# Requesting x^T of the next tile in the HGRN projections, and copying nineteen weight units in the first two tiles

## The diff under test

`wtile` takes units 8 to 26 out of the general pattern: even ones are cast and copied in tile 0, odd ones in tile 1 (before: one of them in tile 0, three in tile 1, ten in tile 2 and five in tile 3). The float32 loads go from 339 to 309; the number of copies stays 116. The four x^T requests of the next tile move from attention blocks 0, 4, 8 and 12 to h units 4, 7, 10 and 13, each behind the end of an HF projection. ScalarE's squares and VectorE's additions move three h units later, the last addition behind `decayed(t, 7)`.

```diff
@@ wtile
-            t_ = (0 if u >= 24 else 2, 2, 3, 2, 1, 2, 1 if u % 16 == 6 else 3, 3)[u % 8]
+            if 8 <= u < 27:
+                t_ = u % 2
+            else:
+                t_ = (0 if u >= 24 else 2, 2, 3, 2, 1, 2, 1 if u % 16 == 6 else 3, 3)[u % 8]
             return min(t_, NTILES - 1)
@@ scalar_program
-                    if has_next(t) and 5 <= i < 21:
-                        x_square(t + 1, i - 5)
+                    if has_next(t) and 8 <= i < 24:
+                        x_square(t + 1, i - 8)
@@ vector_program
-                    if has_next(t) and 7 <= i < 22:
-                        x_add(t + 1, i - 6)
+                    if has_next(t) and 10 <= i < 24:
+                        x_add(t + 1, i - 9)
                 decayed(t, 7)
+                if has_next(t):
+                    x_add(t + 1, 15)
@@ sync_program
                     if n == 0:
                         if t == 0 and g == 3:
                             SP.dma_start(out=npost[:], in_=d_npost).then_inc(npost_ld, 16)
-                        if has_next(t):
-                            sp.wait_ge(h_sb, 16 * t + 4 * g + 4)
-                            x_turned(t + 1, g)
                     read()
                 for i in range(4, 24):
                     read()
+                    if has_next(t) and i in (4, 7, 10, 13):
+                        sp.wait_ge(hf_mm, 8 * t + i // 3)
+                        x_turned(t + 1, i // 3 - 1)
```

## The program it belongs to

```python
h = rms_norm(x, norm_pre)                    # x: (16, 2048, 2048) f32
aq, ak, av, ag, hq, hf, hi, hg, gate_a, gate_h = split(h @ w_in)     # w_in: 2048 x 10752
ya = sliding_window_attention(aq, ak, av, sinks, rel_bias) * silu(ag)
yh = rms_norm(hgrn2_recurrence(hq, hf, hi, lb), hgrn_norm) * silu(hg)
merged = sigmoid(gate_a) * (ya @ w_branch_attn) + sigmoid(gate_h) * (yh @ w_branch_hgrn)
out = x + rms_norm(merged @ w_out, norm_post)
```

## Where the time went without the edit

| What | Value |
|---|---|
| Time, median of 3 runs | 3475.14 us (3474.16 to 3481.41) |
| The profiled execution's own time / its span | 3485.34 us / 3484.2 us |
| TensorE busy | 3425.8 us, 98% of the span |
| VectorE / ScalarE / GpSimd busy | 40% / 36% / 19% |
| Float32 weight loads `sb_Wb<-w_all` | 339, median 12.4 us from issue to landing |
| bf16 weight loads `sb_Wb<-wsc` | 589, median 4.0 us |
| Copies `wsc<-sb_Wb` | 116, median 9.9 us |
| x^T loads `sb_xb<-xt` | 32, median 13.3 us |
| SyncE's x^T requests in tile 0 / 1 / 2 | from 30.9 us / 492.1 us / 956.9 us on |
| Waits of TensorE for `w_all` loads in 40 to 440 us | 6.3 us, four waits |
| in 460 to 500 us / 500 to 600 us | 4.6 us / 7.0 us |
| in 880 to 940 us / 940 to 980 us | 4.2 us / 6.2 us |
| Wait of TensorE for a `wsc` load in 980 to 1040 us | 3.3 us, one |
| DMA share of the core's 16 DMA engines, 580 to 640 us / 1600 to 3450 us | 1.03 / 0.52 |

### One profiled run, no edit

One profiled execution on the slowest core, in us unless ns is written; L12 is line 12 of the kernel. 1 busy time (PEld: TensorE's weight loads), 2 busy tenths in 40 slices (PEclk: granted clock), 3 DMA queues, 4 the chain that ended last, 5 costly groups with the idle time before them and its releaser, 6 DMA issues.

```text
span 3484.2 us, 57458 instructions; the slowest of 8 cores (3472.7 to 3484.2 us)
## 1 busy us (share of the span) xinstructions
PE 3425.8 (98%) x18750; PEld 1627.1 (47%) x18750; DVE 1379.2 (40%) x3322; ACT 1255.8 (36%) x2376; POOL 678.5 (19%) x817
## 2 busy tenths in 40 slices
PE   7999989999999999999999999999999999999998
PEld 3444444444444444444444444544445444454443
DVE  2543235442344423543235432454324532254322
ACT  2544124451144512445125441264412643125421
POOL 1232322323113231121201111021110201102011
PEclk9999999999999999999999999999999999999999
DMA  9999999989999899876874445644456444554344
GB/s 218 166 161 165 196 202 201 190 159 213 223 233 216 183 231 266 241 186 184 240 243 169 138 144 202 217 167 134 160 189 224 158 134 164 188 182 152 134 163 176
DMA packets 166607, 654.08 MB, mean 188 GB/s; under 512 B 19248, under 2 KB 19376, under 8 KB 154032
## 3 DMA queue, kind: packets, MB, share of 16 engines
q1 hardware_dynamic: 112464, 439.10, 37.2%
q0 software_dynamic: 48816, 177.76, 32.2%
q10 hardware_dynamic: 5040, 33.56, 2.5%
HBM read 733.70 MB, written 94.37 MB: 238 GB/s over the span
## 4 chain that ended last, share of the span: by engine, by line
PE 89%; DMA 9%; DVE 1%; issue 1%; POOL 0%; ACT 0%; DVEq 0%; SPq 0%; ACTq 0%; POOLq 0%
PE ps_pb L317 50%; PE ps_pb L536 11%; PE ps_pb L400 6%; PE ps_pb L421 6%; PE ps_pb L514 6%; DMA sb_Wb<-w_all 6%; PE ps_pb L318 3%; DMA wsc<-sb_Wb 2%; PE ps_pb L560 1%; PE ps_pb L355 1%; PE ps_pb L337 1%; DMA out<-sb_arDE 1%; DMA sb_Wb<-wsc 1%; PE ps_pb L461 0%; PE ps_pb L547 0%
## 5 line engine op out<-in xcount | busy, mean ns | idle before, releaser
L317 PE MATMUL ps_pb<-sb_arA,sb_Wb 128*128 128x512 bf16 x8880 | 2023.8, 380 | 29.8 <-DMA sb_Wb<-w_all 26.4
L317 PEld LDWEIGHTS ps_pb<-sb_arA,sb_Wb 128*128 128x128 bf16 x8880 | 854.2, 98 | 1035.2 <-issue 49.0
L536 PE MATMUL ps_pb<-sb_Wb,sb_arB 128*128 128x512 bf16 x2048 | 444.6, 379 | 1.2
L1092 POOL DMA_DIRECT2D sb_Wb<-w_all x339 | 184.9, 546 | 1047.5 <-PE ps_pb L318 465.4
L536 PEld LDWEIGHTS ps_pb<-sb_Wb,sb_arB 128*128 128x128 bf16 x2048 | 199.8, 98 | 244.7 <-issue 4.9
L1058 DVE SCALAR_TENSOR_TENSOR sb_arDE<-sb_arDE,ps_pb 128x512 f32<-128x512 bf16 x128 | 88.1, 688 | 549.6 <-PE ps_pb L514 548.2
L639 ACT ACTIVATE sb_tht<-ps_pb 128x512 f32<-128x512 f32 x192 | 114.6, 597 | 454.4 <-PE ps_pb L318 453.8
L805 ACT ACTIVATE sb_arDE<-ps_pb 128x512 bf16<-128x512 f32 x128 | 76.4, 597 | 526.1 <-PE ps_pb L318 526.0
L421 PE MATMUL ps_pb<-sb_arA,sb_Wb 128*128 128x512 bf16 x1024 | 241.9, 379 | 0.0
L930 DVE SCALAR_TENSOR_TENSOR sb_arB<-sb_tha,ps_pb 128x512 bf16<-128x512 bf16 x128 | 88.0, 688 | 378.7 <-PE ps_pb L421 320.2
L514 PE MATMUL ps_pb<-sb_arA,sb_Wb 128*128 128x512 bf16 x1024 | 231.5, 379 | 0.0
(11 more groups left out here) (112 smaller groups left out, 3064.7 us busy)
## 6 DMA issues: line engine op xcount, KB each, us to landing
sb_Wb<-wsc SPq DMA_DIRECT2D x589, 512.0 KB, 4.0
sb_Wb<-w_all POOLq DMA_DIRECT2D x339, 512.0 KB, 12.4
wsc<-sb_Wb SPq DMA_DIRECT2D x116, 512.0 KB, 9.9
sb_xb<-xt SPq DMA_DIRECT2D x32, 1024.0 KB, 13.3
out<-sb_arDE ACTq DMA_DIRECT2D x31, 1024.0 KB, 12.2
sb_arA<-x SPq DMA_DIRECT2D x8, 1024.0 KB, 7.4
sb_Vh<-x SPq DMA_DIRECT2D x8, 1024.0 KB, 9.2
sb_QaT<-x SPq DMA_DIRECT2D x8, 1024.0 KB, 8.3
```

The lines of the kernel that those rows point to most:

```text
L317: PE.matmul(pb[bank][:], w[:, k, :], hT[:, k, :], start=k == 0, stop=False)
L536: mm = PE.matmul(pb[oc % 6][:], mergedT[:, k, b * 128:(b + 1) * 128], w[:, k - 4 * part, :], start=k == 0, stop=k == 15)
L1092: G.dma_start(out=Wb[:, i % RING, :], in_=wall[i % NU]).then_inc(w_cs[i % RING], 16)
```

## Expected

TensorE, busy for 98% of the span, sets the time, so only its waits and lowered clock can be won: 6 + 6 + 10 us idle plus 8 us clock, 30 us, less some 4 us new waits, gives 3449 us (3436 to 3463 us).

## Timing with the edit

The edit hardly moved the run time (-0.27%).

The changed kernel is faster, by far less than forecast: the ratio to the kernel before is 0.9973 (95% interval 0.9963 to 0.9983), 9 us. The medians of all 16 runs are 3479.48 us before and 3471.36 us after (lowest 3474.00 and 3465.32 us); a few of these runs were disturbed, and the ratio leaves them out. In a later session, on another chip, the same two kernels came out level, 0.9997 (0.9985 to 1.0008).

What follows compares the result with a forecast made beforehand.

Steps and rivals of the forecast that it cites:

- 30 us back: Attention of tiles 0 to 2: about 6 + 6 + 10 us of idle TensorE and 8 us of clock recovered.
- 4 us of new waits: HGRN projections of tiles 0 to 2: some 4 us lost where x^T now meets a DMA share of 1.03.
- TensorE's waits for float32 weights: Early in the kernel, where DMA engines are full: TensorE's largest wait, 26.4 us, counted among what can be won.
- 6 us of idle back: Tile 1 attention: x^T leaves, nine casts become plain loads, six copies come, about 19 us less DMA; 6 us idle recovered.
- the 3.3 us wait beside 1010 us: Tile 2: probably the sign of SyncE held up by the nine copies that leave; SyncE no longer held up after the change.
- early x^T requests cost the attention of tile 0 its waits: Tile 0 attention: x^T requests at 31 us lie ahead of weights TensorE waits for; the change removes 12 us of x^T.
- The prediction's way to the other side: HGRN projections, three tiles: x^T lands late, weight ring runs dry, 14 us new waits each, about 3487 us; chance slower 0.03.
- ScalarE's tanh behind its squares: HGRN projections, part of the slower case: tanh waits behind squares; 14 us of new waits per tile in all.
- the squares would come in time, three units later: Later tiles: a square has four units of about 3.5 us before its piece is needed; ScalarE has banks in hand.

Runs made afterwards that it cites:

- run 9: Not a run label: in "run against run 9 us" it says that the changed kernel's runs against those of the kernel before gave 9 us, ratio 0.9973.

## Afterwards

### Why the prediction was right in its direction and wrong in its size

The forecast was 3449 us, 26 us less than before, from "30 us back, less 4 us of new waits". Measured were 9 us less on one chip (the first, below) and nothing on another (the second). The main cause: two new waits took 13 us on the first chip and 19 us on the second, where the forecast had 4 us. They are late weights in the HGRN projections of tile 0, and a chain through GpSimd in the HI projections of tile 2. On the slower core of each pair of neighbours, which sets the time, the HGRN projections of tile 0 grew from 69.1 to 77.0 us and the HI projections of tile 2 from 34.1 to 39.5 us on the first chip; on the second chip they grew by 12.6 and 6.3 us. Against that, the three attention stages and the starts of tiles 1 and 2 fell by 30.5 us on the first chip (294.1 to 263.6 us), so that under half of it was lost again, and by 19.6 us on the second (297.8 to 278.2 us), where nearly all was lost.

- **That TensorE's waits for float32 weights would mostly go: right on the first chip, wrong on the second.** On the slowest core they went from 26.4 to 6.5 us on the first chip, but from 28.2 to 25.2 us on the second. What went on both is the wait in the attention of tiles 0 and 2 (tile 2: 82.2 to 69.9 us and 81.9 to 69.5 us on the slower cores, 69.5 us being its time without waits).
- **"30 us back": too high, and met on one chip by luck.** The 30 us were the waits and lost clock of the attention on the slowest core of one execution. On the slower cores of all pairs the three attention stages gave back 22.0 us on the first chip and 19.8 us on the second: they had less to lose, and the attention of tile 1 kept most of its waits (76.3 to 73.4 us, and 75.1 to 75.2 us), where the forecast had 6 us of idle back. The HGRN projections of tile 2 gave another 3.0 and 1.1 us. That the sum came to 30.5 us on the first chip is owed to the starts of tiles 1 and 2, 8.5 us shorter there, which the forecast had left as they were; on the second chip they gave nothing. Why the attention of tile 1 kept them stays open.
- **That SyncE is held up by copies in tile 2, for the 3.3 us wait beside 1010 us: the runs agree.** From 900 to 1110 us TensorE waited 1.9 to 5.2 us for bf16 loads on every core before the change, nothing on any core with the new order of copies alone, and 2.7 to 4.4 us with x^T moved alone.
- **That early x^T requests cost the attention of tile 0 its waits: right.** With x^T moved alone that stage took 70.5 us, against 76 to 77 us before.
- **"Some 4 us of new waits": the step that failed most.** The prediction had counted 14 us of DMA time for nine more copies in tile 0, set them against the 12 us of x^T that leave the attention, and called the rest spread out. But x^T doesn't leave tile 0; it moves into the HGRN projections of the same tile, where the DMA engines were full before (share 1.00 from 140 to 200 us). Until their end tile 0 thus has 14 us more to move and none less. On a third chip its HGRN projections took 78.0 us with the new order of copies alone, 69.1 us with x^T moved alone, and 70.6 us with both but x^T at an eighth; with both they took 75.0 us on the first chip and 80.6 us on the second. Attention and HGRN projections of tile 0 together took, on the third chip, 139.6 us with x^T moved and no copy added, 141.0 us with the copies and an eighth of x^T, and 151.2 us with the copies and all of x^T (in its old place). So neither is to blame alone: tile 0 has room for either, and not for both. Before the change the two stages took 145.1 us on the first chip and 146.1 us on the second; with the change, 145.5 and 151.0 us.
- **The prediction's way to the other side** had the weight ring run dry in the HGRN projections of three tiles, 14 us each. It came in tile 0 alone, with 8 us on the first chip and 13 us on the second; with the whole change, those of tiles 1 and 2 took 69.1 to 69.3 us on the slower cores.
- **The wait in the HI projections of tile 2 wasn't in the sum in this form.** I looked for late weights and for ScalarE's tanh behind its squares. What came was a chain through GpSimd: it stood 9.4 us for a copy before a casting load for the unit eight places ahead, and the key product behind it released VectorE, and VectorE TensorE, 4.6 us late. The wait is there with x^T moved alone (40.1 us for the stage, 33.7 us without waits), and gone, GpSimd's wait for a copy with it, with the new order of copies alone or with small x^T pieces (33.7 us). So it takes x^T's bytes in that stage, and what they delay is the copy. With the key work put first on GpSimd the stage took 35.2 us, where the changed kernel took 37.2 and 37.5 us on other chips.
- **That the squares would come in time, three units later: right** as far as seen; with x^T pieces of an eighth and the squares where the change has them no core waited in HI.
- **The waits read from the profile were taken off the wrong number.** They came from an execution of 3485 us and were subtracted from a median of 3475 us. Profile against profile the change gave 19 us (3485.3 to 3466.2 us), run against run 9 us. The runs behind the first ratio spread from 3474.0 to 3488.2 us for the kernel before and from 3465.3 to 3474.6 us for the changed one; the profile of the first was among its long ones, that of the second among its short ones. A second profile of the kernel before had no fewer waits (295.1 against 291.3 us in the five stages), but on a chip that is slower for it, so what a short run of it waits for wasn't seen.
- **The time is that of the slowest core, and neighbours don't gain alike.** Between the cores of a pair lay 8 us before and 14 us after on the first chip, 9 and 24 us on the second. The slower one waits at the start of tile 1 (33.7 against 24.6 us) and in HI of tile 2 (41.2 against 33.8 us) on the second chip. The Trainium skill (HBM Reference, Specifications (TRN2)) says that the two cores of a pair share the bandwidth of one memory domain. The traces agree as far as one core of each pair is behind, not always the same one; that the memory makes it wasn't tested. Between the chips, the changed kernel's slower cores differ most at the start of tile 1 (25.3 against 33.7 us), the start of tile 2 (24.5 against 29.4 us) and the HGRN projections of tile 0 (77.0 against 81.7 us); why they do, the runs don't show. The wait at the start of tile 1 isn't made by x^T's bytes: with x^T pieces of an eighth it was 34.8 us on the slower cores.

### What to carry to other kernels

Where the DMA engines are full, moving a transfer by a stage pays only if the stage it moves to has room; sum the traffic up to the end of that stage, moved and added together, before calling an addition spread out. Look at what stands behind an early request in an in-order engine's program: a prefetch that waits for its buffer holds back compute that somebody needs now. And where cores run beside each other, read the stages on the slower core of each pair, for a mean over the cores can promise more than the time will give (on the second chip the slower cores gained 3 us and the quicker ones 18 us). A wait read from one core of one execution is that core's; take it from several, and off that execution's own time.

### What the runs showed of the hardware

A casting load takes its time by what else is in the queues. The DMA issues of core 1 from 130 to 200 us (count, KB each, median us from issue to landing), in the kernel before, in the changed one, and with the copies alone:

```profile
sb_Wb<-w_all POOLq DMA_DIRECT2D x21, 512.0 KB, 8.5
wsc<-sb_Wb SPq DMA_DIRECT2D x2, 512.0 KB, 8.4
```

```profile
sb_Wb<-w_all POOLq DMA_DIRECT2D x17, 512.0 KB, 25.3
sb_xb<-xt SPq DMA_DIRECT2D x4, 1024.0 KB, 18.3
wsc<-sb_Wb SPq DMA_DIRECT2D x3, 512.0 KB, 9.7
```

```profile
sb_Wb<-w_all POOLq DMA_DIRECT2D x19, 512.0 KB, 21.4
wsc<-sb_Wb SPq DMA_DIRECT2D x3, 512.0 KB, 9.5
```

The DMA share is full in all three, but the landing went from 8.5 to 25.3 us. A load is requested eight units, 27.6 us (8 x 3.45 us), ahead, so with 25.3 us in the median some come too late, which TensorE's waits show. The median alone doesn't tell it: with x^T at an eighth it was 21.9 us on this core, and nothing waited. The copies, in the other queue, hardly slowed in this stretch (8.4 to 9.7 us): queue 0 took the delay. Behind x^T pieces in their own queue they did slow: from 60 to 130 us they took 10.4 us in the changed kernel, and 18.2 us where only the order of copies is new and three x^T pieces are requested among them. The Trainium skill (DMA: Bandwidth & Descriptors, SWDGE vs HWDGE vs iDMA) says that GpSimd's DMAs and those of the other engines feed different queues within a DMA engine, which takes them by turns. The traces agree as far as the loads of queue 0, which carries most of the traffic there, grow slow when queue 1 gets more to do, while queue 1's copies stay near their time.

The granted clock fell with short waits (a mean over 20 us in which it stood at 2.4 GHz for most of the time and at 1.2 GHz for the rest): to 0.83 in the 20 us in which TensorE idled for 5.5 us, and to 0.94 for 2.8 us of idle (480 to 500 us, the two cores above). That adds to the idle time, but not every wait costs clock: core 1 of the kernel before idled for 5.6 us from 40 to 100 us, in several waits of at most 1.9 us, at a granted clock of 1.00.
